# Keeping gate chunk 0 of the input projection on chip between the two token tiles of a layer

## The edit

Both pieces of gate chunk 0 get two slots of their own. They are loaded in the first tile of a layer (stages 0 and 2), read from the same slots in the second (stages 1 and 3), and their load there is dropped. Outside the time when they hold these pieces, the two slots serve the other loads. There are six slots of 8 KB per partition in place of four. The 16 KB per partition come from `hrow` (4 KB), whose uses move into `mixers`, from the third row of `attention` (4 KB), as the scores are added and exponentiated in place in `probs` and the top-k work keeps 8 lists in place of 16, and from space that was unused.

```diff
--- before.py
+++ after.py
@@ -96,7 +96,9 @@
 PARTIAL = [(s, name, part) for s, name, part in LOADS if name not in BRANCHES and part < parts_of(name) - 1]
 PARTIAL_AT = {load: i for i, load in enumerate(PARTIAL)}
 RING = 12
-W_SLOTS = 4
+
+KEPT = ((("gate", 0), 0), (("gate", 0), 1))
+W_SLOTS = 4 + len(KEPT)
 W_EXTRA = RING // 2
 W_AHEAD = 2
 W_WORDS = 2048
@@ -106,15 +108,27 @@
 
 
     ring = range(W_SLOTS, W_SLOTS + W_EXTRA)
-    slots, fills, olds, last, count = [], [], [], {}, {}
+    slots, fills, olds, last, count, held = [], [], [], {}, {}, set()
     second = LOAD_AT[1, "c", 0]
     for n, (s, name, part) in enumerate(LOADS):
-        if n < LOAD_AT[0, "wc", 0]:
-            slot = min(list(range(W_SLOTS)) + list(ring), key=lambda z: last.get(z, -1))
+        own = [z for z in range(W_SLOTS) if z not in held]
+        if (name, part) in KEPT:
+            slot = W_SLOTS - len(KEPT) + KEPT.index((name, part))
+            if s % TILES:
+
+                held.remove(slot)
+                slots.append(slot)
+                fills.append(count[slot])
+                olds.append(None)
+                last[slot] = n
+                continue
+            held.add(slot)
+        elif n < LOAD_AT[0, "wc", 0]:
+            slot = min(own + list(ring), key=lambda z: last.get(z, -1))
         elif second <= n < second + W_AHEAD:
             slot = ring[W_EXTRA - W_AHEAD + n - second]
         else:
-            slot = min(range(W_SLOTS), key=lambda z: last.get(z, -1))
+            slot = min(own, key=lambda z: last.get(z, -1))
         olds.append(last.get(slot))
         last[slot] = n
         count[slot] = count.get(slot, 0) + 1
@@ -193,7 +207,6 @@
         wuq = sb("wuq", [P, 2, C_HEADS * C_QK])
         wukv = sb("wukv", [P, C_HEADS * P])
         keys = sb("keys", [P, HEADS, KEYS])
-        hrow = sb("hrow", [P, D])
         hT = sb("hT", [P, KC, P])
 
         rms = sb("rms", [P, 2])
@@ -208,7 +221,7 @@
         qTC = sb("qTC", [C_QK, C_HEADS, P])
         kTC = sb("kTC", [C_QK, C_HEADS, SEQ])
         vC = sb("vC", [P, TILES, C_HEADS * HD])
-        attention = sb("attention", [P, 3, 2 * 2 * SEQ])
+        attention = sb("attention", [P, 2, 2 * 2 * SEQ])
         negmax = sb("negmax", [P, 2, 2])
 
         denom = sb("denom", [P, 2, 2])
@@ -229,14 +242,15 @@
 
         y = mixers[:, 0:10 * P]
         yT = mixers[:, 10 * P:20 * P].rearrange("p (b t) -> p b t", b=10)
-        logits = attention[:, 0, :].rearrange("p (b m n) -> p b m n", b=2, m=2)
+
+        probs = attention[:, 0, :].rearrange("p (b m n) -> p b m n", b=2, m=2)
         probsT = attention[:, 1, :].rearrange("p (b n) -> p b n", b=2)
-        probs = attention[:, 2, :].rearrange("p (b m n) -> p b m n", b=2, m=2)
-
-        scores = attention[:, 0:2, :].rearrange("p a (j k) -> p (a j) k", k=KEYS)
-        pqT = attention[:, 2, :].rearrange("p (h t) -> p h t", h=HEADS)
-
-        diags = attention[:, 2, :].rearrange("p (d t) -> p d t", d=DIAGS)
+
+
+        scores = attention[:, 0, :].rearrange("p (j k) -> p j k", k=KEYS)
+        pqT = attention[:, 1, :].rearrange("p (h t) -> p h t", h=HEADS)
+
+        diags = attention[:, 1, :].rearrange("p (d t) -> p d t", d=DIAGS)
         onehot = gates[0:BUCKETS + 2, 0:BANK]
         table = gates[0:BIAS_HEADS + 1, BANK:2 * BANK]
         lam_at = 2 * BANK
@@ -264,7 +278,7 @@
         pos, at = gates[:, at:at + 2 * PICKS].bitcast(U32).rearrange("p (j k) -> p j k", j=2), at + 2 * PICKS
         posf, at = gates[:, at:at + 2 * PICKS].rearrange("p (j k) -> p j k", j=2), at + 2 * PICKS
         part, at = gates[:, at:at + 2 * PICKS].rearrange("p (j k) -> p j k", j=2), at + 2 * PICKS
-        mix = hrow
+        mix = mixers[:, 0:D]
         tmp = attention[:, 0, :].rearrange("p (b n) -> p b n", b=2)
         tmp = [tmp[:, half, :] for half in range(2)]
 
@@ -394,7 +408,7 @@
 
         def final_dst(t):
 
-            return hrow[:, :] if t == 0 else mixers[:, 0:D]
+            return mixers[:, t * D:(t + 1) * D]
 
         block = ctx.enter_context(nc.Block())
 
@@ -433,6 +447,8 @@
                 return w[l].rearrange("(c p) n -> p c n", p=P)[:, part * kc:(part + 1) * kc, at:at + n]
 
             def load_piece(s, name, part):
+                if s % TILES and (name, part) in KEPT:
+                    return
                 n = LOAD_AT[s, name, part]
                 if W_OLD[n] is not None:
 
@@ -638,11 +654,9 @@
                 b = g % 2
                 act.wait_ge(neg_ready.sem, neg_ready.at(s, g))
 
-                if g >= 2:
-                    act.wait_ge(pT_ready.sem, pT_ready.at(s, g - 2))
                 for m in range(2):
                     acc = {} if kind_of(g)[0] == "A" else {"accum_out": denom[:, b, m:m + 1]}
-                    last = nc.scalar.activation(probs[:, b, m, 0:nk], logits[:, b, m, 0:nk], ACT.Exp,
+                    last = nc.scalar.activation(probs[:, b, m, 0:nk], probs[:, b, m, 0:nk], ACT.Exp,
                                                 bias=negmax[:, b, m:m + 1], **acc)
                 last.then_inc(e_ready.sem, 1)
 
@@ -811,7 +825,7 @@
                     V.tensor_copy(gains[:, :, :, :].rearrange("p l j c -> p (l j c)"), psT[:, 0:DEPTH * 2 * KC])\
                         .then_inc(gains_sb, 1)
                     turned_x(s, HT0, 0)
-                mean_square(stat[:, 0:1], xs[:, t, :], hrow[:, :], D).then_inc(mean_ready.sem, 1)
+                mean_square(stat[:, 0:1], xs[:, t, :], mixers[:, 0:D], D).then_inc(mean_ready.sem, 1)
                 if s > 1:
                     turned_x(s, HT0, 0)
                 dve.wait_ge(root_ready.sem, root_ready.at(s, 0))
@@ -946,10 +960,10 @@
                 dve.wait_ge(s_ready.sem, s_ready.at(s, g))
 
                 if g >= 2:
-                    dve.wait_ge(e_ready.sem, e_ready.at(s, g - 2))
+                    dve.wait_ge(pT_ready.sem, pT_ready.at(s, g - 2))
                 raw = score_banks(s, g)[:, :].rearrange("p (m n) -> p m n", m=2)[:, :, 0:nk]
-                link(V.tensor_tensor(logits[:, b, :, 0:nk], raw, add, ALU.add))
-                V.tensor_reduce(negmax[:, b, :], logits[:, b, :, 0:nk], AX.X, ALU.max, negate=True)\
+                link(V.tensor_tensor(probs[:, b, :, 0:nk], raw, add, ALU.add))
+                V.tensor_reduce(negmax[:, b, :], probs[:, b, :, 0:nk], AX.X, ALU.max, negate=True)\
                     .then_inc(neg_ready.sem, 1)
 
             def weigh(s, g, l, nk):
@@ -1068,13 +1082,13 @@
                     settle()
                     for j, raw in zip(lists, raws):
                         V.max_index(topi[:, j, 0:8], tops[:, j, 0:8], raw)
-                        noted(V.match_replace(scores[:, j, :], tops[:, j, 0:8], raw, NEG))
+                        noted(V.match_replace(scores[:, j % 8, :], tops[:, j, 0:8], raw, NEG))
                     settle()
                     for j in lists:
-                        noted(V.max(tops[:, j, 8:16], scores[:, j, :]))
+                        noted(V.max(tops[:, j, 8:16], scores[:, j % 8, :]))
                     settle()
                     for j in lists:
-                        noted(V.max_index(topi[:, j, 8:16], tops[:, j, 8:16], scores[:, j, :]))
+                        noted(V.max_index(topi[:, j, 8:16], tops[:, j, 8:16], scores[:, j % 8, :]))
                     steps.part(counts[0])
                 settle()
                 lists = slice(2 * first, 2 * (first + n))
```

## What the kernel has to compute

```python
for l in range(2):
    h = rmsnorm(x, g_mix[l])
    proj = h @ w_in[l]               # A q/k/v | B q/k/v | C c_q, c_kv, k_rope | 3 gate logits
    y_a, y_b, y_c = dilated_attention(..), diff_attention(..), mla_attention(..)
    g = sigmoid(gates.reshape(bsz, seq, 3, d))
    mix = g[0] * (y_a @ w_branch_a[l]) + g[1] * (y_b @ w_branch_b[l]) + g[2] * (y_c @ w_branch_c[l])
    x = x + mix @ w_out[l]
    h2 = rmsnorm(x, g_ffn[l])
    # 8 heads choose 16 of 16,384 experts each: idx (128 per token), gate = softmax of their scores
    act = gelu(einsum('tkd,td->tk', u[idx], h2))
    x = x + einsum('tk,tkd->td', gate * act, v_e[idx])
out = rmsnorm(x, g_final)
```

## Where the time went without the edit

| what | value |
|---|---|
| time, median of 3 runs (lowest to highest) | 1837.53 us (1836.24 to 1839.88) |
| the profiled execution: its own time, its span | 1834.21 us, 1832.3 us |
| VectorE, TensorE matmul, GpSimd busy | 1462.8, 1105.6, 982.8 us |
| memory read | 700.97 MB, of them gathers 536.94 MB |
| chain of work that ended last, by engine | DMA 40%, VectorE 37%, TensorE 10% |
| SyncE's queue waiting for TensorE's projections to free a slot | 901.3 us, 99 waits |

### Profiler output for the unedited kernel

How to read it: one execution, slowest core, us unless ns; L and a number is a source line. 1 busy time by engine, 2 the same in 40 slices (tenths; PEclk the granted TensorE clock), 3 DMA queues, 4 the chain that set the end, 5 groups by cost and what they waited for, 6 DMA issues and landing times.

```text
span 1832.3 us, 11120 instructions
## 1 busy us (share of the span) xinstructions
PE 1105.6 (60%) x2767; PEld 494.0 (27%) x2767; DVE 1462.8 (80%) x2817; ACT 241.6 (13%) x541; POOL 982.8 (54%) x1028
## 2 busy tenths in 40 slices
PE   8988764655777676563777757665577730004554
PEld 4444421332322232221232223233332210001111
DVE  1134999998779975788978995599889999997777
ACT  1231111111011001112011100111201100001010
POOL 0000536565447653555546774455556777777773
PEclk9989986877789898885899988977779975556887
DMA  9946999999999999999999999999999999999997
GB/s 331 333 178 228 375 402 360 409 405 407 403 406 394 367 385 402 408 407 407 407 404 408 382 368 404 405 410 404 408 404 408 400 361 410 409 410 410 409 410 310
DMA packets 220306, 703.07 MB, mean 384 GB/s; under 512 B 19681, under 2 KB 32817, under 8 KB 220243
## 3 DMA queue, kind: packets, MB, share of 16 engines
q0 software_dynamic: 147456, 536.94, 74.5%
q1 hardware_dynamic: 72787, 165.43, 24.2%
HBM read 700.97 MB, written 1.32 MB: 383 GB/s over the span
## 4 chain that ended last, share of the span: by engine, by line
DMA 40%; DVE 37%; PE 10%; issue 5%; POOL 5%; SPq 1%; ACT 1%; DVEq 0%; POOLq 0%; ACTq 0%
DMA rows<-peer_v,index 16%; DMA rows<-peer_u,index 15%; DVE acc L752 13%; DVE rows L742 9%; DMA weights<-w_in 8%; PE proj L1227 7%; POOL rows L527 5%; PE proj L1214 1%; DVE gates L1125 1%; DVE gates L1126 1%; DVE gates L1123 1%; DVE topi L1070 1%; DVE topi L1077 1%; DMA rows<-w_in 1%; PE psT L1424 1%
## 5 line engine op out<-in xcount | busy, mean ns | idle before, releaser
L527 POOL DMA_INDIRECT rows<-peer_u,index x512 | 489.6, 956 | 535.2 <-DVE rows L742 280.8
L742 DVE SCALAR_TENSOR_TENSOR rows<-rows,acc 128x1024 f32<-128x1024 f32 x512 | 608.3, 1217 | 82.6 <-DMA rows<-peer_u,index 76.9
L527 POOL DMA_INDIRECT rows<-peer_v,index x512 | 493.0, 963 | 293.0 <-DVE acc L752 161.2
L1227 PE MATMUL proj<-weights,hT 128*128 128x512 f32 (+2 forms) x960 | 482.1, 658 | 86.3 <-DMA weights<-w_in 69.9
L752 DVE SCALAR_TENSOR_TENSOR acc<-rows,coef,acc 128x1024 f32<-128x1024 f32 x352 | 452.8, 1286 | 97.9 <-DMA rows<-peer_v,index 75.0
L1424 PE MATMUL psT<-rows,attention 128*128 128x512 f32 x304 | 189.5, 708 | 325.1 <-ACT attention L549 172.3
L1227 PEld LDWEIGHTS proj<-weights,hT 128*128 128x128 f32 x960 | 204.3, 220 | 335.2 <-issue 211.9
L1424 PEld LDWEIGHTS psT<-rows,attention 128*128 128x128 f32 x304 | 49.3, 203 | 462.0 <-DMA rows<-peer_v,index 288.4
L1424 PE MATMUL psO<-rows,attention 128*128 128x512 f32 x304 | 173.2, 655 | 0.0
L1357 PE MATMUL psT<-ident,attention 128*128 128x128 f32 x96 | 23.0, 345 | 137.3 <-DVE recip L978 51.8
L549 ACT ACTIVATE attention<-ident,coef 128x128 f32<-128x128 f32 x152 | 58.0, 399 | 331.4 <-PE psO L1424 327.1
(11 more groups left out here) (176 smaller groups left out, 861.5 us busy)
## 6 DMA issues: line engine op xcount, KB each, us to landing
weights<-w_in SPq DMA_DIRECT2D x62, 1024.0 KB, 16.9
weights<-w_out SPq DMA_DIRECT2D x16, 1024.0 KB, 14.9
weights<-w_pq SPq DMA_DIRECT2D x16, 1024.0 KB, 16.1
weights<-w_in SPq DMA_DIRECT2D x20, 768.0 KB, 11.4
rows<-w_in SPq DMA_DIRECT2D x10, 1024.0 KB, 14.8
rows<-peer_u,index POOLq DMA_INDIRECT x512, 14.3
rows<-peer_v,index POOLq DMA_INDIRECT x512, 11.6
weights<-w_c SPq DMA_DIRECT2D x8, 768.0 KB, 12.9
```

The costliest lines, as they stand in the source:

```text
L527: pool.indirect_dma_start(rows[:, slot, :], None, (peer_u, peer_v)[phase], bass.IndirectOffsetOnAxis(ap=index[:, s % 2, k:k + 1], axis=0))\
L742: V.scalar_tensor_tensor(out=rows[:, slot, :], in0=rows[:, slot, :], scalar=1.0, in1=acc[:, :], op0=ALU.mult, op1=ALU.mult, accum_out=acts ...
L1227: last = nc.tensor.matmul(bank[:, 0:width], hT[:, k, :], w[:, c, i * width:(i + 1) * width], start=(k == 0), stop=(k == KC - 1))
```

## Timing with the edit

The kernel needs nearly the same time, 0.42% less.

| | before | after |
|---|---|---|
| time, median (lowest to highest) | 1837.38 us (1833.51 to 1839.88), 8 runs | 1829.55 us (1828.52 to 1831.26), 8 runs |
| the profiled execution: time, span | 1834.21, 1832.3 us | 1828.71, 1826.7 us |
| memory read | 700.97 MB | 696.78 MB |

The ratio is 0.9958 with a 95% interval of 0.9948 to 0.9968: the kernel became faster by 7.8 us. The two spans differ by 5.6 us.

A forecast was written before the change was run, and what follows sets the result against it. The prediction took the kernel to be bound by its DMA engines where the change acts. Savings of 5.2 us (stage 3), 4 us (stage 1) and 1 us (run-ahead) summed to 10 us, giving 1827.5 us, range 1821 to 1834.

The forecast's parts named there:

- all three terms of its sum: Whole kernel: 5.2 us from stage 3, 4 us from stage 1 and 1 us from run-ahead, summing to 10 us.
- Stage 3 gives its whole share back, 5.2 us.: Stage 3, ending on peer_u gathers: dropping 2.10 MB at 396 to 408 GB/s saves 5.2 us.
- The waits that the prediction named: Stage 3, TensorE: waits of 0.75 and 3.63 us for the two dropped pieces go, inside the 5.2 us.
- Stage 1 counts 4 of its 5.2 us.: Stage 1, where VectorE is as full as DMA: the dropped pieces save 4 of their 5.2 us.
- Where DMA is full the run-ahead only moves bytes, 1 us.: Stage 0's loads and stage 2's start: two further slots let loads run two pieces ahead, allowed 1 us.
- The shared buffers cost nothing.: In-place scores, scratch row in the mixers and eight top-k buffers: sharing should cost nothing.
- The rival,: Six slots running ahead into stage 2 delay late peer_v gathers: 5 us added, 1843 us; chance of slower 0.05.

## Looking back

### Why the size came out near the forecast and its placement did not

The forecast was 1827.5 us and the kernel took 1829.55 us. Direction and size held, 7.8 us for a forecast of 10. But all three terms of its sum were off: 9.2 us were counted in stages 1 and 3, which gave about 1 us, and 1 us for the run-ahead, which gave 4.2 to 5.0. That the total still came near is partly luck: the gain came in a stage whose loads had not been changed.

**The main cause.** The dense first half of stage 2 (projections, attention and the `peer_u` rows of the stage before) became shorter: 226.9 us where it had taken 231.9, because 24 weight pieces were issued within it in place of 26. In four profiled executions with 26 pieces it took 231.4 to 232.4 us, in four with 24 pieces 226.9 to 228.4 us, 4.2 us apart in the mean. The two pieces fewer are of 768 KB, 1.57 MB together, and at 402 GB/s that is 3.9 us; the chain of waits of that half lay on transfers for 75.1% of its time before. The gain needs the dropped load of stage 1: with six slots and every load kept, stage 2 also started with six pieces on chip, but issued 26 and took 231.4 us. The two pieces not loaded in stage 1 were turned into two pieces issued ahead, and these paid in stage 2, when the run-ahead went from six back to four.

**"Stage 3 gives its whole share back, 5.2 us."** This step failed. The first half of stage 3, which reads gate chunk 0 without loading it, took 228.17 us against 228.20, and 26 pieces were issued in it in both kernels: once the kept chunk had been used, its two slots took the `w_c` pieces, which had been issued in the second half before. The waits that the prediction named, 0.75 and 3.63 us before the matmuls of the chunk, did vanish, and TensorE was done with the chunk about 6 us earlier in the stage. But the chain of waits, which had lain on gathers of `peer_u` for 39.9% and on weights for 26.4% of that half, lay on the gathers alone for 72.6% after the change, and these shared the DMA engines with as many weight pieces as before, at 402 and 403 GB/s. (The two `w_c` pieces are smaller, by 0.5 MB together; the bytes moved in the half did not fall, 91.7 and 92.0 MB.) With the two slots left unused after the kept chunk, 24 pieces were issued and the half took 224.3 us, 3.9 us below the changed kernel. With the two slots used for the kept chunk alone it took 224.5 us, 3.7 us below the kernel before: even with nothing in its place, the dropped pair was worth 3.7 us there and not 5.2. The missing bytes surfaced instead in the second half of stage 3, where two slices of the bandwidth fell by 32 and 17 GB/s, and that second half gained 0.5 us in the mean. Its chain of waits lay on VectorE's `acc` steps for 40.6% and on gathers for 21.4% of its time before, which bears out that bytes are worth less there; no run tested that by itself.

**"Stage 1 counts 4 of its 5.2 us."** This step failed too: the first half of stage 1 gave 0.25 us. Here too the pair was replaced by `w_c`. And even when it was not, with the two slots used for the kept chunk alone, that half lost only 1.0 us, within the scatter of the others. The missing bytes fell mostly into 260 to 290 us, where VectorE was busy for 29.3 of 30 us and the DMA engines had room already: the share sank from 0.91 to 0.78 and the bandwidth from 332 to 270 GB/s in place of the time. The prediction said that the kernel is bound by its DMA engines where the change acts, and read a share of 0.99 from 280 to 337 us as full; the chain of waits of that half lay on VectorE's work on the rows for 36.3% and on gathers for 26.7%. It had seen that VectorE was full there, and still counted four fifths of the bytes.

**"Where DMA is full the run-ahead only moves bytes, 1 us."** The prediction let the two further slots load ahead and gave that 1 us. The run-ahead did only move bytes, but what follows from it was not drawn: it moved them out of stage 2's first half, and that was the largest gain of all, 4.2 to 5.0 us.

**"The shared buffers cost nothing."** This held. With the buffers shared, four slots and nothing kept, the kernel took 1836.23 us, a ratio to before of 0.9996 (0.9986 to 1.0005).

**The rival,** that the run-ahead would delay the `peer_v` gathers and give 1843 us, did not come: the second half of stage 1, in which six slots run ahead, took 209.45 us against 209.44.

**What stays open.** The parts located in the traces of stages 2 and 3 are 4.2 to 5.0 us in stage 2 and 0.5 to 0.75 us in stage 3, of 7.8 us. The spans of the two profiled executions differ by 5.6 us only, since that of before was a fast one, 3.2 us below the median. Stage 0 scattered from 165.4 to 170.3 us over the eight profiled executions, in the mean 167.9 us with 10 slots and 166.6 us with 12; whether the two further slots gain something there is not settled. The kernel with six slots and nothing kept was 1.9 us faster than before (0.9979 to 0.9998), which would fit. A kernel that gains 4 us in both layers was tried by leaving the two slots unused once the kept chunk had been used in stage 3: its stretches showed both gains, its median of 1828.15 us was only 1.2 us below that of the changed kernel, with overlapping intervals.

The Trainium skill, "Perfetto Trace Analysis", section "Optimization Strategy", says: "Sometimes, kernels have multiple regimes, where the most-contended engine changes over time." The traces agree: the chain of waits lay on transfers for 75.1% of stage 2's first half before and on VectorE's `acc` steps for 40.6% of stage 3's second half, and two pieces were worth 4.2 us in the first halves of stages 2 and 3, and 0.5 to 1 us in the first half of stage 1 and in the second half of stage 3.

### What to carry to other kernels

A dropped load frees its slot as well as its bytes, and a loader that runs as far ahead as its slots allow fills the gap at once; the gain appears where the run-ahead shrinks again. So count the pieces issued, and their sizes, between two marks of the kernel's own work, before and after, rather than placing the gain where the load stood. And take bytes over bandwidth as time only in stretches where the chain of waits lies on transfers. A mean DMA share of 1 over a long stretch, beside a VectorE busy for 98% of it, was no sign of such a place: cut the stretch finer and look for room.

### What the runs showed of the hardware

A mean DMA share hid where the engines had room. From 230 to 340 us it was 1.00 at 386 GB/s, but 30 us of this stood at 0.91 and 332 GB/s, while stretches beside them reached 1.03; so 1.00 was not a full stretch. Without one pair of pieces these 30 us sank to 0.78 and 270 GB/s, and the first half of stage 1 around them took 256.7 us where it had taken 257.7, within the scatter. With gathers of 4 KB rows and weight pieces together, no slice of any kernel moved more than 410 GB/s. The Trainium skill, "DMA: Bandwidth & Descriptors", section "Specifications", gives 435 GB/s as the ceiling of the fabric; the traces stay 25 GB/s below it.
